# Down products: 66 of 70 weight low parts per block made on VectorE, sums at other units, and banks passed once per product kind

## What was changed

The first four units of a block keep their weight low part on GpSimd; for the other 66 VectorE makes it right after the factor's low part, with the semaphore of the factors. GpSimd does only the four weight sums of each pair of tiles (numbered 0 to 3) and then the last four low parts. Its first and second sums follow each other for each tile pair; its third waits for unit 7+i of the round, its fourth for unit 15+i. VectorE's sums come behind the low parts of units 5, 7, 15 and 25 (+i) in the first round, 1, 5, 15 and 25 (+i) in the second. A unit starts when both high parts are there, does high by high in all four banks, then high by low, then low by high, each waiting for its own low part. ScalarE makes the factor's high part ahead of the weight's. The high and low parts of the last hidden tiles move from units 8 and 10 to 18 and 21. Some waits of the loads and of the first pair of the up product change with it. The core of the diff:

```diff
-LAST_HIGH, LAST_LOW = 8, 10
+LAST_HIGH, LAST_LOW = 18, 21
+POOL_LOWS = 4
...
+FACTOR_SUMS = sorted((STEP_UNITS * _r + _at + _i, _n, _r, _i) for _r in range(ROUNDS) for _n in range(4) for _i in range(ROUND)
+                     for _at in (((5, 7, 15, 25), (1, 5, 15, 25))[min(_r, 1)][_n],))
...
 # SyncE, loads of the next round
-                        sp.wait_ge(s("parts_split"), of.down_high(u0 + 5 * ROUND + i))
+                        sp.wait_ge(s("factor_lo"), of.factor_low(u0 + 5 * ROUND + i))
                         down_tiles(i, r)
...
 # GpSimd, down_sum
-                    if s_ == 1:
-                        pool.wait_ge(s("parts_split"), of.down_high(STEP_UNITS * r + i))
+                    if n == 0:
+                        if STEP_UNITS * r + i >= POOL_LOWS:
+                            pool.wait_ge(s("factor_lo"), of.factor_low(STEP_UNITS * r + i))
+                        else:
+                            pool.wait_ge(s("parts_split"), of.down_split(i))
...
-                    elif s_ == 3:
+                    elif n == 2:
+                        pool.wait_ge(s("product_quarters"), of.unit(STEP_UNITS * r + 7 + i))
                         ins = pool.tensor_tensor(a21(i), a21(i), a22(i), ALU.add)
                     else:
-                        pool.wait_ge(s("parts_split"), of.down_high(STEP_UNITS * r + ROUND + i))
-                        pool.wait_ge(s("parts_summed"), of.down_summed(sum_after(r, 2, i)))
+                        pool.wait_ge(s("product_quarters"), of.unit(STEP_UNITS * r + 15 + i))
+                        pool.wait_ge(s("parts_summed"), of.down_summed(down_sum_at(1, r, i)))
...
-                for u in range(UNITS + 4):
-                    if u + 1 < UNITS and 1 <= unit_of(u + 1)[1] <= 4:
-                        down_sum(*unit_of(u + 1))
+                for u in range(POOL_LOWS):
                     down_low(u)
+                for r in range(ROUNDS):
+                    for i in range(ROUND):
+                        down_sum(0, r, i)
+                        down_sum(1, r, i)
+                    for i in range(ROUND):
+                        down_sum(2, r, i)
+                    for i in range(ROUND):
+                        down_sum(3, r, i)
+                for n in range(4):
+                    down_low(UNITS + n)
...
 # TensorE, first pair of the up product
+                    pe.wait_ge(s("factor_lo"), factors + (4 if name == "ffn2" else 8))
+                    part_product(1, 3, out(3), *difference[1])
                     pe.wait_ge(s("factor_lo"), factors + 8)
-                    part_product(1, 3, out(3), *difference[1])
-                    pe.wait_ge(s("factor_lo"), factors + (12 if name == "ffn2" else 8))
                     part_product(1, 4, out(4), *difference[0])
...
 # TensorE, down_unit
-                    pe.wait_ge(s("parts_split"), of.down_high(u))
-                    pe.wait_ge(s("factor_lo"), of.factor_low(u))
-                    for o in range(4):
-                        if not i:
-                            pe.wait_ge(s("evacuated"), of.evacuated(BLOCKED, 4 * (g + 1)) if g < 2 else of.added(4 * (g - 2) + o + 1))
-                        w = slice(o * P, (o + 1) * P)
-                        fresh = s_ in (0, 1, 3) and i == 0
-                        for m, (a, v) in enumerate(((down_hi, factor_hi), (down_hi, factor_lo), (down_lo, factor_hi))):
+                    pe.wait_ge(s("parts_high"), of.down_high(u))
+                    pe.wait_ge(s("factor_hi"), of.factor_high(u))
+                    fresh = s_ in (0, 1, 3) and i == 0
+                    for m, (a, v) in enumerate(((down_hi, factor_hi), (down_hi, factor_lo), (down_lo, factor_hi))):
+                        if m == 1:
+                            pe.wait_ge(s("factor_lo"), of.factor_low(u) - (u >= POOL_LOWS))
+                        elif m == 2:
+                            if u < POOL_LOWS:
+                                pe.wait_ge(s("parts_split"), of.down_split(u))
+                            else:
+                                pe.wait_ge(s("factor_lo"), of.factor_low(u))
+                        for o in range(4):
+                            if not i and not m:
+                                pe.wait_ge(s("evacuated"), of.evacuated(BLOCKED, 4 * (g + 1)) if g < 2 else of.added(4 * (g - 2) + o + 1))
+                            w = slice(o * P, (o + 1) * P)
                             last = pe.matmul(step_bank(g, o), a[slot][:, w], v[x], start=(fresh and m == 0),
                                              stop=(i == ROUND - 1 and m == 2), skip_group_check=True)
...
 # ScalarE
                 for u in range(UNITS):
-                    down_high(u)
                     if u:
                         factor_high(u)
+                    down_high(u)
...
 # VectorE, factor_low
-                    if u + 1 < UNITS and 1 <= unit_of(u + 1)[1] <= 4:
-                        factor_sum(*unit_of(u + 1))
                     dve.wait_ge(s("factor_hi"), of.factor_high(u))
                     dve.tensor_tensor(factor_lo[u % 4], factor_source(name, s_, i), factor_hi[u % 4].bitcast(F32), ALU.subtract)\
                        .then_inc(s("factor_lo"), 1)
+                    if u >= POOL_LOWS:
+                        slot = down_slot(u)
+                        dve.wait_ge(s("parts_high"), of.down_high(u))
+                        dve.tensor_tensor(by_o(down_lo[slot]), down_source(name, s_, i), by_o(down_hi[slot]).bitcast(F32), ALU.subtract)\
+                           .then_inc(s("factor_lo"), 1)
+                    for at, n, r_, i_ in FACTOR_SUMS:
+                        if at == u:
+                            if n in (0, 3):
+                                dve.wait_ge(s("factor_lo"), of.factor_low(STEP_UNITS * r_ + ROUND * (n == 3) + i_))
+                            factor_sum(n, r_, i_)
```

## What the kernel has to compute

```python
def conv_glu(...):      # first block: gated, with a convolution of 3 over time on the gate
    ...                 # hidden (T, 2816)
    return hidden @ w_down

# second block
u = rms_norm(h, g_ffn_pre[l])
y = (jax.nn.silu(u @ w_gate[l]) * (u @ w_up[l])) @ w_down[l]
h = h + rms_norm(y, g_ffn_post[l])
```

## The kernel as it stood

| | |
|---|---|
| median of 3 runs | 2837.5 us (2836.41 to 2838.53) |
| profiled execution, its own time | 2834.84 us |
| span of the profiled execution | 2833.0 us |
| granted TensorE clock, mean | 0.991 |
| TensorE busy | 2721.9 us (96%) |
| VectorE busy | 1788.5 us (63%) |
| GpSimd busy | 1585.5 us (56%) |
| ScalarE busy | 1131.6 us (40%) |
| chain that ended last | PE 65%, DVE 14%, issue 13%, POOL 4%, DMA 2%, ACT 2% |

### One profiled run, no edit

The page is one execution under the profiler, slowest core; times in us unless marked ns, Lnnn a source line. Parts: engine busy times, 40 slices in busy tenths (PEclk is TensorE's granted clock), DMA queues, the critical chain, the costliest instruction groups (busy, mean ns, idle before and its releaser), DMA issues.

```text
span 2833.0 us, 36043 instructions
## 1 busy us (share of the span) xinstructions
PE 2721.9 (96%) x13022; PEld 2223.0 (78%) x13022; DVE 1788.5 (63%) x1909; ACT 1131.6 (40%) x1874; POOL 1585.5 (56%) x914
## 2 busy tenths in 40 slices
PE   8999999999999999899999999999998999998989
PEld 6888788887788887677887777778876888886766
DVE  7888552336866667977845447893368433338795
ACT  4256531332333333333414425553365333333334
POOL 4322213124699997977566331643345787788683
PEclk9999999999999999999999999999999999999999
DMA  4101232011122225030422111332023222223403
GB/s 150 38 23 49 93 104 75 30 67 45 60 89 85 74 85 193 23 126 17 163 97 90 46 38 46 130 108 68 30 91 132 75 81 89 85 82 137 149 16 119
DMA packets 84199, 233.51 MB, mean 82 GB/s; under 512 B 8433, under 2 KB 8689, under 8 KB 83313
## 3 DMA queue, kind: packets, MB, share of 16 engines
q1 hardware_dynamic: 73824, 199.06, 20.1%
q10 hardware_dynamic: 10256, 32.86, 3.1%
HBM read 193.62 MB, written 38.27 MB: 82 GB/s over the span
## 4 chain that ended last, share of the span: by engine, by line
PE 65%; DVE 14%; issue 13%; POOL 4%; DMA 2%; ACT 2%; ACTq 0%; SPq 0%; POOLq 0%; DVEq 0%
PE products L842 19%; PE others L1303 13%; PE products L1303 12%; DVE act_lo L3180 4%; PE products L1368 3%; PE others L1368 3%; POOL w_lo L655 2%; PE products L936 1%; DVE work L3197 1%; DMA w_raw<-wstream 1%; PE others L842 1%; PE products L1238 1%; DVE work L2650 1%; DMA raw<-wstream 1%; PE products L965 1%
## 5 line engine op out<-in xcount | busy, mean ns | idle before, releaser
L652 POOL TENSOR_TENSOR w_hi<-w_raw,small 128x1024 fp32r<-128x1024 f32 x54 | 108.5, 2010 | 582.5 <-PE products L842 326.6
L842 PE MATMUL products<-act_hi,w_hi 128*128 128x512 f32 x864 | 346.7, 401 | 1.5 <-DVE act_lo L2606 1.3
L711 POOL TENSOR_TENSOR w_lo<-w_raw,w_hi 128x512 fp32r<-128x512 f32 x200 | 306.3, 1535 | 69.4 <-ACT w_hi L2097 69.3
L842 PE MATMUL products<-act_hi,w_lo 128*128 128x512 f32 x864 | 337.8, 391 | 0.0
L842 PE MATMUL products<-act_lo,w_hi 128*128 128x512 f32 x864 | 337.7, 391 | 0.0
L655 POOL TENSOR_TENSOR w_lo<-w_raw,w_hi 128x1024 fp32r<-128x1024 f32 x94 | 254.0, 2703 | 145.7 <-ACT w_hi L2449 141.5
L842 PEld LDWEIGHTS products<-act_hi,w_hi 128*128 128x128 f32 x864 | 162.9, 189 | 42.2 <-issue 7.3
L2097 ACT ACTIVATE w_hi<-w_raw 128x512 fp32r<-128x512 f32 x240 | 146.2, 626 | 123.4 <-PE products L1303 53.1
L842 PEld LDWEIGHTS products<-act_hi,w_lo 128*128 128x128 f32 x864 | 162.7, 188 | 35.1
L842 PEld LDWEIGHTS products<-act_lo,w_hi 128*128 128x128 f32 x864 | 163.0, 189 | 31.4 <-issue 0.2
L936 PE MATMUL products<-act_hi,w_hi 128*128 128x512 f32 x408 | 166.4, 408 | 8.5 <-DVE act_lo L3630 4.9
(11 more groups left out here) (617 smaller groups left out, 7568.6 us busy)
## 6 DMA issues: line engine op xcount, KB each, us to landing
w_raw<-wstream SPq DMA_DIRECT2D x155, 512.0 KB, 3.5
w_raw<-wstream SPq DMA_DIRECT2D x168, 256.0 KB, 2.6
parked_hidden<-work SPq DMA_DIRECT2D x40, 512.0 KB, 2.9
raw<-wstream SPq DMA_DIRECT2D x28, 512.0 KB, 7.0
raw<-parked_hidden SPq DMA_DIRECT2D x20, 512.0 KB, 6.8
work<-parked_hidden SPq DMA_DIRECT2D x20, 512.0 KB, 7.2
work<-xT ACTq DMA_DIRECT2D x16, 512.0 KB, 9.2
work<-wstream SPq DMA_DIRECT2D x12, 512.0 KB, 6.3
```

What stands on the lines that cost most here:

```text
L652: pool.tensor_tensor(w_hi[:, slot, :], w_raw[:, slot, :], zeros, ALU.add)\
L711: pool.tensor_tensor(ring_lo[slot], part_source[(n - 1) % 7], ring_hi[slot].bitcast(F32), ALU.subtract)\
L842: last = pe.matmul(out[:, c], a[:, ws, w], x[:, k, c], start=(k == 0 and i == 0), stop=(k == KT - 1 and i == 2))
```

## On the chip

Faster: a run takes 1.4% less time than it did.

| | before | changed |
|---|---|---|
| median | 2838.0 us (4 runs, 2836.4 to 2838.7) | 2798.7 us (4 runs, 2792.1 to 2803.1) |
| profiled execution, its span | 2833.0 us | 2790.2 us (the fastest of the four, 2792.09 us) |
| ratio to before | | 0.986, 95% interval 0.984 to 0.988 |
| TensorE busy | 2721.9 us (96%) | 2713.7 us (97%) |
| VectorE busy | 1788.5 us (63%) | 1776.0 us (64%) |

A forecast was written before the change was run, and what follows sets the result against it. It took alternating GpSimd and VectorE work, 3.4 us per down unit with sums against 2.72, as the bound, not TensorE. 75 us lost before, about 37 after (20 bunched sums, 17 starting waits): minus 38, giving 2799 us, between 2782 and 2819.

The forecast's parts named there:

- some 75 us: Down units of both feed-forward blocks: windows of 219.6 and 226 us against about 182 and 189 needed at 2.72 us per unit.
- small gaps: Down units: high products that start before the low parts are ready hide most small gaps; no separate size given.
- 37 us lost: Both blocks' down units: about 37 us still lost after the change, from 75 before, so minus 38 us.
- Waits at the start of the down products: Start of the two blocks' down products: another 17 us left as lost, an estimate.
- Bunched sums: Units 0 to 11 of each round, where 15 GpSimd sums stand: 5 us left lost per round, 20 in all.
- three units of lead: Crowded units: VectorE needs roughly 38 us for ten units, TensorE 27; the lead covers about half the difference.
- the wait at the twelfth unit: Down units: 4.84 us idle, then matmuls at 0.63 instead of 0.39, should mostly go; second sums no longer queue behind low parts.

## Looking back

### Why the prediction was right, and which of its terms were not

**What held the kernel before.** The forecast said that the 140 down units lost some 75 us against 2.72 us per unit, because GpSimd and VectorE alternate when both have elementwise work, so that two operations on each per unit take 3.4 us. That holds for the greater part of the loss. The stages took 228.3 and 227.6 us against 190.4 each. Where sums are made, most units start 3.4 us behind the one before, as here in the timeline of TensorE in the kernel before (first matmul of a unit: start, us, operation, idle before and its releaser):

```profile
1183.49 0.47 PE L1368 MATMUL others<-act_hi,w_hi 128*128 128x512 f32 x1 [1.71 <-DVE act_lo L3180]
...
1186.89 0.47 PE L1368 MATMUL others<-act_hi,w_hi 128*128 128x512 f32 x1 [0.40 <-DVE act_lo L3180]
...
1190.28 0.47 PE L1368 MATMUL others<-act_hi,w_hi 128*128 128x512 f32 x1 [0.41 <-DVE act_lo L3180]
```

With 15 of 20 GpSimd sums per round shrunk to an eighth of their columns, nothing else touched, the old kernel took 2794.1 us in place of 2836.6.

**The main cause of the gain** is that 66 of 70 weight low parts per block moved from GpSimd to VectorE. That move alone (with a few small waits elsewhere left as the change has them) took 2795.9 us, 41.8 below the kernel before; of the 39.4 us between the profiled executions 35.1 lie in the two stages. GpSimd needs 1.29 us for one such operation with VectorE idle, VectorE about 0.60 from one start to the next, and a pair of both takes 1.7. With the move a unit with sums takes VectorE 2.91 us in place of 3.4. The Trainium skill, "SBUF — State Buffer", section "Who interferes with whom", says that a VectorE instruction with two SBUF inputs contends with a GpSimd instruction that reads SBUF, and one with at most one SBUF input, outside the 2-port modes, does not; what they contend for is called the port below. By that rule the trace agrees: the additions that read a bank of PSUM stay at 2.47 us for four in the crowded stretches, and a GpSimd sum beside them takes 1.27 us, while the low parts, both inputs in SBUF, go from 0.68 to 1.77.

**The other parts.** The forecast expected small gaps to be hidden by the new order of the unit. It is worth 5.4 us alone and 4 to 7 beside the move. The new places of the sums, with the last hidden tiles moved, cost about 7 to 9 us: 2795.9 to 2805.4 us with the old order of the unit, 2790.4 to 2798.7 with the new one. The forecast saw that fifteen of a round's twenty GpSimd sums would stand near the first eleven units, and that VectorE would run short there; it did not price the alternative of leaving them one unit ahead, which is better.

**That the sum came out within 1 us is luck: two of its terms were wrong in opposite directions.** The forecast left 37 us lost, the profiled execution lost 35 (it was the fastest of four, 6.6 us below the median). But the forecast cut this loss wrongly:

- *Waits at the start of the down products, 17 us in all: they were nothing.* The first step of five units, 7.6 and 7.3 us too long before, loses nothing in either block. The kernel before waited 5.2 and 4.5 us ahead of its fifth unit. That was not the pace of 3.4 us but the order of GpSimd's work: it came to the fifth weight low part only behind a sum that waited for a transfer, as its timeline in the kernel before shows:

```profile
1129.10 1.27 POOL L746 TENSOR_TENSOR raw<-raw 128x512 f32<-128x512 f32 x1 [7.92 <-DMA raw<-wstream]
1130.33 1.72 POOL L766 TENSOR_TENSOR w_lo<-work,w_hi 128x512 fp32r<-128x512 f32 x1
```

  With that low part on VectorE, GpSimd waits alone. In the old kernel with shrunk sums the queue stayed, and the first step stayed 7.0 and 6.1 us too long.
- *Bunched sums, 5 us per round, 20 in all: they cost 35.* The changed kernel lost 9.0 and 13.5 us in the two first rounds, 6.1 and 6.4 in the two second ones, and all but about 2 of it in the stretches where VectorE's first and second sums meet GpSimd's. The forecast took VectorE to need 11 us more than TensorE there and three units of lead to cover half of that (three units are 8.2 us, nearer three quarters). But the worst units took 6.8 to 7.4 us each, as follows.

**The step that missed: the wait at the twelfth unit.** The forecast said that the 4.84 us of idle there, and the slow matmuls behind it, should mostly go, since second sums no longer queue behind low parts. The step of five units that holds it went only from 22.7 to 20.6 us in the first block and from 22.7 to 20.9 in the second. The reason given was wrong as well: the wait was for VectorE, and what VectorE did in it was the low parts of the last hidden tiles, placed behind the eleventh unit (timeline of VectorE, kernel before):

```profile
1152.52 4.53 DVE L3203 TENSOR_TENSOR diff_lo<-work,diff_hi 128x1024 fp32r<-128x1024 f32 x2
1156.98 1.74 DVE L3165 TENSOR_TENSOR work<-raw,work 128x512 f32<-128x512 f32 x1
1158.64 1.75 DVE L3180 TENSOR_TENSOR act_lo<-work,act_hi 128x512 fp32r<-128x512 f32 x1
```

With GpSimd's sums shrunk in the old kernel these two still took 4.53 us and TensorE still waited 2.7. The change moved them behind the 22nd unit, where TensorE does not wait for them in the first block and 1.2 us in the second. What took their place is VectorE's own sums. In this stretch each unit gives VectorE two low parts and two sums, and GpSimd makes ten sums in a row, so that every one of the four operations meets one of GpSimd's: four at 1.7 us are 6.8 us per unit. The second block of the changed kernel shows it, first VectorE, then TensorE at the tenth unit, which took 7.38 us:

```profile
2556.67 1.77 DVE L3190 TENSOR_TENSOR work<-work 128x512 f32<-128x512 f32 x1
2558.37 1.76 DVE L3199 TENSOR_TENSOR tmp<-work,raw 128x512 f32<-128x512 f32 x1
2560.05 1.75 DVE L3211 TENSOR_TENSOR act_lo<-raw,act_hi 128x512 fp32r<-128x512 f32 x1
2561.73 1.77 DVE L3216 TENSOR_TENSOR w_lo<-work,w_hi 128x512 fp32r<-128x512 f32 x1
```

```profile
2561.86 1.21 PE L1403 MATMUL others<-act_lo,w_hi 128*128 128x512 f32 x4 [2.75 <-DVE act_lo L3211]
```

In the first block the largest gap is at the thirteenth unit:

```profile
1154.81 1.20 PE L1403 MATMUL products<-act_lo,w_hi 128*128 128x512 f32 x4 [2.58 <-DVE act_lo L3211]
1156.51 1.82 PE L1403 MATMUL products<-act_hi,w_lo 128*128 128x512 f32 x4 [0.50 <-DVE w_lo L3216]
```

With three others the gaps at the eleventh to thirteenth unit are 5.4 us, and four matmuls take 1.8 to 1.9 us behind them against 1.07 elsewhere. The granted clock fell there (window, length, busy us and count of PE, PEld, DVE, ACT and POOL, clock, DMA):

```profile
1151.00:1156.00 5.00, 2.42 (x10) 1.35 (x8) 5.00 (x7) 1.16 (x3) 4.84 (x5) 1.00 0.02 3
1156.00:1160.00 4.00, 3.50 (x10) 2.78 (x10) 4.00 (x4) 3.03 (x5) 4.00 (x3) 0.60 0.00 0
```

A mean of 0.60 is the lower of the clock's two levels, 1.2 GHz, for most of those 4 us; TensorE had been busy for 2.4 of the 5 us before.

The first block has one thing more. A single second sum on GpSimd took 9.10 us, and VectorE ran thirteen operations at full pace meanwhile (timeline of GpSimd, then the first and last of VectorE's):

```profile
1134.08 9.10 POOL L771 TENSOR_TENSOR work<-raw 128x512 f32<-128x512 f32 x1 [0.17 <-POOL raw L765]
```

```profile
1134.14 0.68 DVE L3211 TENSOR_TENSOR act_lo<-raw,act_hi 128x512 fp32r<-128x512 f32 x1
...
1141.36 0.69 DVE L3211 TENSOR_TENSOR act_lo<-work,act_hi 128x512 fp32r<-128x512 f32 x1
1143.93 1.02 DVE L3216 TENSOR_TENSOR w_lo<-work,w_hi 128x512 fp32r<-128x512 f32 x1 [1.89 <-ACT w_hi L2180]
```

VectorE then waited for ScalarE, which waited for that very sum, and TensorE waited 1.53 us for the same high part. But this is not what the step loses: the second block had no such hold, the two engines took turns from the start, and its steps 1 and 2 lost 12 us together against 8.8 in the first block.

**What is still lost.** With 15 of 20 GpSimd sums per round shrunk the changed kernel took 2769.0 us, 29.7 less. About 13 us of loss in the two stages remain there. Whether they come from the second sums, which were left whole, or from VectorE's own work was not separated.

### What to carry to other kernels

When two engines that share a port both feed TensorE, count their operations per unit of TensorE's work, in the most crowded units and not on the average, and price a pair by what the crowded stretch of the trace shows (here 1.7 us) and not by what each takes alone (1.29 and 0.60); the work belongs on the engine that holds the port for less time, even if that engine gets more instructions. A test that shrinks the suspect engine's other work (here its sums) shows before anything is moved whether it is the limit. Before a wait is put down to a queue, read what the engine that ends it did during it: here it was two operations that belonged to no unit at all. And undo the parts of a change one at a time: of three parts here one gave more than all, one gave a little, and one took some back.

### What the runs showed of the hardware that was not expected

- **One engine can be kept off the port over many operations of the other.** In the down stages of the kernel before, GpSimd and VectorE took turns, each operation at about 1.75 us. In the changed kernel one GpSimd operation of 1.29 us took 9.10 us while VectorE ran thirteen at 0.60 us each, and another one 11.31 us (start, us, operation, in the timeline of GpSimd):

```profile
1170.26 11.31 POOL L778 TENSOR_TENSOR raw<-raw,work 128x512 f32<-128x512 f32 x1 [1.18 <-PE others L1403]
```

  The second cost nothing, since its result was needed later. It is not rare: the changed kernel has two more of 6.1 us, in its second rounds, the kernel with the low parts alone one of 6.26, the one with low parts and order one of 6.80, and the old kernel with small sums one of 4.64. In each of them GpSimd's operation ended 1.13 to 1.16 us after the last of an unbroken row of VectorE operations with both inputs in SBUF; additions from PSUM that followed did not hold it. What decides between turns and this was not tried: the same second sum, with the same VectorE operations beside it, took turns in the second block of the changed kernel.
- **Whether the spread of the runs grew with it is not shown.** The changed kernel's four runs span 11.0 us and those of the kernel with the low parts alone 2.1. The first four runs of the kernel before span 2.3, but thirteen later ones 7.9. That turns and long holds fall out differently from run to run would explain a wide spread; it is a guess, since only one execution of each kernel was traced.
